# Sample states of mLSTM and RWKV: outputs read from the old states, new states made in the first pass over v, rows of 576 columns

**Profile.** How to read it: one execution, slowest core, us unless ns; L and a number is a source line. 1 busy time by engine, 2 the same in 40 slices (tenths; PEclk the granted TensorE clock), 3 DMA queues, 4 the chain that set the end, 5 groups by cost and what they waited for, 6 DMA issues and landing times. The chain is left out here.

```text
span 4519.4 us, 66811 instructions
## 1 busy us (share of the span) xinstructions
PE 4259.3 (94%) x26027; PEld 3576.2 (79%) x26027; DVE 2877.5 (64%) x4717; ACT 2000.3 (44%) x4180; POOL 1369.1 (30%) x617
## 2 busy tenths in 40 slices
PE   8977789999999999999999877999999999999998
PEld 7954678888887878888879856888888787888887
DVE  4275655888765536666663378588876553666666
ACT  3221223278877732222232223327887773222222
POOL 0000002333343344444440000233335344444443
PEclk9977899999999999999999889999999999999999
DMA  5332225366696665555532431535669666555553
GB/s 176 94 124 67 63 89 103 80 162 180 173 268 183 176 218 198 183 201 188 198 119 85 129 95 43 104 80 161 180 175 268 184 177 214 198 183 202 187 199 115
DMA packets 553453, 703.27 MB, mean 156 GB/s; under 512 B 54362, under 2 KB 457427, under 8 KB 532659
## 3 DMA queue, kind: packets, MB, share of 16 engines
q1 hardware_dynamic: 545540, 681.40, 50.3%
q0 software_dynamic: 4608, 16.78, 1.2%
q10 hardware_dynamic: 2990, 0.82, 0.1%
HBM read 549.44 MB, written 145.01 MB: 154 GB/s over the span
## 5 line engine op out<-in xcount | busy, mean ns | idle before, releaser
L2943 PE MATMUL ps<-h_parts,u_parts 128*128 128x512 f32 x6144 | 1467.5, 396 | 6.5 <-PEq L2377 6.5
L2943 PEld LDWEIGHTS ps<-h_parts,u_parts 128*128 128x128 f32 x6144 | 1145.4, 189 | 259.4 <-POOL u_parts L2330 7.0
L3219 PE MATMUL ps<-w_parts,v_parts 128*128 128x512 f32 x4080 | 938.8, 389 | 0.0
L2330 POOL TENSOR_TENSOR u_parts<-u_turned,u_parts 128x1024 fp32r<-128x1024 f32 x256 | 617.0, 2410 | 952.9 <-ACT u_parts L2325 952.9
L3219 PEld LDWEIGHTS ps<-w_parts,v_parts 128*128 128x128 f32 x4080 | 765.9, 188 | 158.9
L3219 PE MATMUL ps<-first_w,first_v 128*128 128x512 f32 x2064 | 486.1, 391 | 7.2 <-PEq L2867 7.2
L2317 DVE STREAM_TRANSPOSE u_turned<-u_rows 128x1024 f32<-128x1024 f32 x256 | 317.7, 1241 | 265.8 <-POOL u_parts L2330 146.5
L3219 PEld LDWEIGHTS ps<-first_w,first_v 128*128 128x128 f32 x2064 | 390.2, 189 | 89.5 <-issue 8.0
L2852 ACT ACTIVATE onehots<-onehots,choice 128x128 fp32r<-128x128 f32 x1024 | 328.2, 399 | 2.1 <-DVE onehots L2825 2.1
L2856 ACT ACTIVATE onehots<-onehots,choice 128x128 fp32r<-128x128 f32 x1024 | 325.9, 394 | 0.0
L3148 DVE TENSOR_TENSOR w_parts<-w_rows,w_parts 128x512 fp32r<-128x512 f32 x86 | 211.2, 2455 | 157.7 <-ACT w_parts L3143 157.7
(11 more groups left out here) (608 smaller groups left out, 5834.5 us busy)
## 6 DMA issues: line engine op xcount, KB each, us to landing
u_rows<-in_peer_u_dram SPq DMA_DIRECT2D x1024, 128.0 KB, 3.6
u_rows<-in_peer_v_dram SPq DMA_DIRECT2D x86, 1024.0 KB, 4.9
hidden_tiles<-hidden SPq DMA_DIRECT2D x256, 256.0 KB, 2.3
gate_matrices<-h SPq DMA_DIRECT2D x64, 1024.0 KB, 6.4
gates<-gate_matrices SPq DMA_DIRECT2D x32, 2048.0 KB, 7.9
u_turned<-hidden_tiles SPq DMA_DIRECT2D x256, 256.0 KB, 3.5
arena<-in_ada_w_dram SPq DMA_DIRECT2D x48, 1024.0 KB, 6.6
v_rows<-in_peer_v_dram SPq DMA_DIRECT2D x42, 1024.0 KB, 4.9
```

The costliest lines, as they stand in the source:

```text
L2330: s.nc.gpsimd.tensor_tensor(q.uTs[:, (n + 1) % 3, 1], q.uT[:, n % 2], q.uTs[:, (n + 1) % 3, 0].bitcast(F32), ALU.subtract).then_inc(q.u_re ...
L2943: ins = mm(ps[:, n % 2, :], q.uTs[:, (n + 1) % 3, wp, k, :], q.hs[:, xp, k, 0:T], start=k == 0 and (wp, xp) == (0, 0), stop=k == DT - 1 an ...
L3219: ins = nc.tensor.matmul(ps[:, o, :], q.vs[n % 3][:, vp, o * P:(o + 1) * P], q.ws[n % 3][:, wp], start=n == 0 and (vp, wp) == (0, 0), stop ...
```

**Starting point.**

| | before |
|---|---|
| time, median of 3 runs | 4507.43 us (4506.72 to 4509.97) |
| time of the profiled execution | 4521.15 us |
| its span | 4519.4 us |
| PE busy | 4259.3 us (94%) |
| DVE busy | 2877.5 us (64%) |
| ACT busy | 2000.3 us (44%) |
| POOL busy | 1369.1 us (30%) |
| matmuls over u (L2943) | 1467.5 us busy, 6144 of them, in two layers |
| matmuls over v (L3219) | 938.8 + 486.1 us busy, 4080 + 2064 of them |
| granted TensorE clock, mean | 0.961 |

**Reference program.**

```python
# mLSTM, one token: f, i from the gates, m the running maximum
C_new = f * C + i * outer(k, v)
n_new = f * n + i * k
h = (q @ C_new) / max(|q . n_new|, exp(-m))
# RWKV-7, one token: S is value x key
sa = -(S @ kk)
S_new = S * w[None, :] + outer(sa, kk * a) + outer(v, k)
y = S_new @ r
# PEER
gate, experts = top16(h @ w_q @ keys)          # product keys, 8 heads
out = sum(gate * gelu(u[experts] . h) * v[experts])
```

**Change tried.**

1. The mLSTM's sample stage is gone. Its gates, its normalizer and its output are made in the prompt's stage: the output is the read of the old state, by f times q, plus (q . i k) v, so that the new state isn't needed for it. The RWKV masks are made in that stage too.
2. RWKV's sample stage reads from the old state by two rows (kk, and w times r) for two samples at a time; the rest of the output is sums over products of columns. The rows needed for the new states are stored to DRAM.
3. The 16 new states are made in layer 0's pass over v, one in every seven tiles: load the old state and the spread rows to `s.h`, some eight or nine VectorE instructions, store.
4. NP is 576, and buffers are moved to make room: several routing buffers lie in `s.rstd`, others in `s.h` and `s.cols`.

```diff
-NP = 528
+NP = 576
...
     def take_parts(self, s, name, *shape):
-        at, n = self.arena.place(int(np.prod(shape)))
+        used = int(np.prod(shape)) - (NP - N if shape[-1] == NP else 0)
+        at, n = self.arena.place(used)
...
 def mlstm_prompt(s, e):
...
+                if c < 2:
+                    pe.wait_ge(s.ml_asked.sem, s.ml_asked.at(1))
...
+            def sample_reads():
+                for b in range(B):
+                    pe.wait_ge(s.state_loaded[b].sem, s.state_loaded[b].at(16))
+                    for h in range(AH):
+                        mm(ps[CW * h:CW * h + B, 7, 0:P], e.qm[:, h, b, :], e.Cs[:, b * AH + h, :], start=b == 0, stop=False)
+                pe.wait_ge(s.step_dve.sem, s.step_dve.at(2))
+                for h in range(AH):
+                    ins = mm(ps[CW * h:CW * h + B, 7, 0:P], e.dk[:, h, :], e.v[:, TT, at(h)], start=False, stop=True)
+                ins.then_inc(s.step_pe.sem, 1)
...
             ins.then_inc(s.ml_counted.sem, 1)
+            sample_sums()
+            sample_reads()
             read(0)
+            pe.wait_ge(s.step_dve.sem, s.step_dve.at(3))
             for c in range(1, TT):
                 read(c)
                 spread(c - 1)
+            sample_columns()
             spread(TT - 1)
...
             masked(1)
+            sample_rows()
             for c in range(TT):
                 keyed(c)
...
             v.tensor_copy(e.n_out[:, 0:AH], e.n[:, TT - 1, :])
+            sample_ratio()
+            rwkv_masks(s, e, dve)
             inverse(0)
...
-def mlstm_samples(s, e):
...
 def rwkv_samples(s, e):
...
+            for pair in range(B // 2):
+                S = e.S[:, 2 * pair:2 * pair + 2].rearrange("p b a k -> p b (a k)")
...
+                v.tensor_tensor(e.sprod[:], S.unsqueeze(2).to_broadcast([P, 2, 2, 256]),
+                                ps[:, first:first + 2, :].rearrange("p b (i x) -> p b i x", i=2), ALU.mult).then_inc(
+                                    s.step_dve.sem, 1)
+                dve.wait_ge(s.step_dve.sem, s.step_dve.at(2 + pair))
+                link(v.tensor_reduce(e.sa[:, 2 * pair:2 * pair + 2].rearrange("p b i a -> p (b i a)"),
+                                     e.sprod.rearrange("p b i (a k) -> p (b i a) k", k=64), AX, ALU.add))
...
+            e.mods.on_pe(pe, range(SIDE_MODS))
...
+STATES, STATE_STEP, STATE_FIRST = 16, 7, 6
...
+def load_state(s, q, sp, j):
+    place, there = state_place(s, j), q.st_loaded[j % 4].sem
+    if j >= 4:
+        sp.wait_ge(q.st_stored[j % 4].sem, q.st_stored[j % 4].at(state_stores(j - 4)))
+    if j < B:
+        sp.dma_start(place[:, 0:512].rearrange("p (h v) -> p h v", h=AH),
+                     s.io["state_mlstm_C"][0, j].rearrange("h k v -> k h v")).then_inc(there, 16)
+        sp.dma_start(place[:, 512:1024], s.vrow_dram[j:j + 1, 0:512].to_broadcast([P, 512])).then_inc(there, 16)
+        return
...
+def update_state(s, q, dve, j):
...
+        for h in range(AH):
+            ins = v.tensor_scalar(values[:, h], values[:, h], kept[:, 1, at(h)], None, ALU.mult)
+        link(ins)
+        for h in range(AH):
+            ins = v.scalar_tensor_tensor(S[:, h], S[:, h], kept[:, 0, at(h)], values[:, h], ALU.mult, ALU.add)
+        ins.then_inc(q.st_done.sem, 1)
+        return
+    S, b_, kb, decay = (place[:, 256 * i:256 * i + 256].rearrange("p (a k) -> p a k", a=4) for i in range(4))
+    link(v.tensor_tensor(S, S, decay, ALU.mult))
+    for a in range(4):
+        ins = v.scalar_tensor_tensor(S[:, a], b_[:, a], kept2[:, 0, at(a)], S[:, a], ALU.mult, ALU.add)
+    link(ins)
+    for a in range(4):
+        ins = v.scalar_tensor_tensor(S[:, a], kb[:, a], kept2[:, 1, at(a)], S[:, a], ALU.mult, ALU.add)
+    ins.then_inc(q.st_done.sem, 1)
...
 def peer_outputs(s, q, layer):
...
             for n in range(1, NK):
                 gate_rows(s, q, dve, n)
+                for j in range(states):
+                    if n == STATE_FIRST + STATE_STEP * j + 1:
+                        update_state(s, q, dve, j)
                 low_w(s, q, dve, n)
...
-            q.gate = whole("gate", [P, NH, TOPK])
+            spare = s.rstd[:, 0:4 * HK].rearrange("p (a h k) -> p a h k", a=4, h=NH)
+            q.gate, q.ab, pos = spare[:, 0], spare[:, 1:3], spare[:, 3]
```

More of the change, by code:

```diff
@@ L1107, in read, with stabilisers, sample_sums, sample_columns @@
                 ins.then_inc(s.ml_read.sem, 1)
+            def stabilisers():
+                for h in range(AH):
+                    for i, kind in enumerate((0, 2)):
+                        ins = mm(ps[:, 7, (i * AH + h) * B:(i * AH + h + 1) * B], s.sel[:, h, :], rw[:, kind, T:N],
+                                 start=True, stop=True)
+                ins.then_inc(s.step_pe.sem, 1)
+            def sample_sums():
+                pe.wait_ge(s.step_dve.sem, s.step_dve.at(1))
+                for h in range(AH):
+                    ins = mm(ps[0:B, 5, h:h + 1], e.qkw[:, h, :], s.ones[:, 0:1], start=True, stop=True)
+                ins.then_inc(s.step_pe.sem, 1)
+                for h in range(AH):
+                    mm(ps[CW * h:CW * h + B, 6, 0:1], e.nqs[:, h * B:(h + 1) * B], s.ones[:, 0:1], start=True, stop=True)
+                    mm(ps[CW * h:CW * h + B, 6, 1:2], rw[:, 3, T:N], s.ident[:, h:h + 1], start=True, stop=True)
+            def sample_reads():
[4 more added lines that the diff above has]
+                pe.wait_ge(s.step_dve.sem, s.step_dve.at(2))
+                for h in range(AH):
+                    ins = mm(ps[CW * h:CW * h + B, 7, 0:P], e.dk[:, h, :], e.v[:, TT, at(h)], start=False, stop=True)
+                ins.then_inc(s.step_pe.sem, 1)
+            def sample_columns():
+                pe.wait_ge(s.ml_kept.sem, s.ml_kept.at(1))
+                nc.tensor.transpose(ps[:, 0, 0:P], e.srow[:], s.ident[:]).then_inc(s.step_pe.sem, 1)
             def spread(c):
@@ L1191, in _, with sample_rows, sample_ratio @@
             v.memset(e.rest[:], 0.0)
-            v.memset(e.pick[:], 0.0)
+            v.memset(e.count[:], 0.0)
+            v.memset(e.qm[:], 0.0)
+            v.memset(e.dk[:], 0.0)
+            v.memset(e.srow[:], 0.0)
             link(v.tensor_scalar(e.neg[:], s.upper[:], 1e30, -1e30, ALU.mult, ALU.add))
-            link(v.memset(e.pick[:, 3:4], 1.0))
+            link(v.memset(e.count[:, 3:4], 1.0))
+            def sample_rows():
+                hb = lambda ap: ap.rearrange("p (h b) -> p h b", h=AH)
+                k, q, w, decay = e.qkc[:, 4:8, T:N], e.qkc[:, 0:4, T:N], hb(e.sv[:, 0, :]), hb(e.sv[:, 1, :])
+                n = s.cols[:, 3, 64:96].rearrange("p (b h) -> p h b", h=AH)
+                dve.wait_ge(s.step_act.sem, s.step_act.at(1))
+                v.tensor_copy(e.kept[:, 0, :], e.sv[:, 1, :])
+                v.tensor_tensor(hb(e.kept[:, 1, :]), k, w, ALU.mult)
+                v.tensor_tensor(e.qm.rearrange("p h b c -> p h (b c)")[:, :, 0:B * B:B + 1], q, decay, ALU.mult)
+                link(v.tensor_tensor(hb(e.n_new[:]), n, decay, ALU.mult))
+                link(v.tensor_tensor(e.n_new[:], e.n_new[:], e.kept[:, 1, :], ALU.add))
+                v.tensor_tensor(e.qkw[:], hb(e.kept[:, 1, :]), q, ALU.mult)
+                v.tensor_copy(e.n_out[:, AH:AH + AH * B].rearrange("p (b h) -> p h b", h=AH), hb(e.n_new[:]))
+                v.tensor_tensor(hb(e.nqs[:]), hb(e.n_new[:]), q, ALU.mult).then_inc(s.step_dve.sem, 1)
+            def sample_ratio():
+                dve.wait_ge(s.step_act.sem, s.step_act.at(2))
+                r, den = e.scol[:, 1:2], ps[:, 6, 0:1]
+                link(v.scalar_tensor_tensor(r, den, -1.0, e.scol[:, 0:1], ALU.mult, ALU.max))
+                link(v.tensor_tensor(r, r, den, ALU.max))
+                link(v.reciprocal(r, r))
+                for h in range(AH):
+                    some = slice(CW * h, CW * h + B)
+                    ins = v.tensor_scalar(e.srow[some, :], ps[some, 7, 0:P], r[some], None, ALU.mult)
+                ins.then_inc(s.step_dve.sem, 1)
             masked(0)
             masked(1)
+            sample_rows()
             for c in range(TT):
@@ L1217, in _ @@
             done(TT - 1)
+            dve.wait_ge(s.step_pe.sem, s.step_pe.at(4))
+            v.tensor_copy(s.h[:, 0:4, T:N], ps[:, 0, 0:P].rearrange("p (h c) -> p h c", h=AH)[:, :, 0:B])
+        @block.gpsimd
+        def _(pool):
+            block_masks(s, pool, e.bd, (16, 32, 64))
         @block.sync
         def _(sp):
+            for b in range(B):
+                sp.dma_start(e.Cs[:, b * AH:(b + 1) * AH, :],
+                             s.io["state_mlstm_C"][0, b].rearrange("h k v -> k h v")).then_inc(s.state_loaded[b].sem, 16)
+            sp.dma_start(s.vrow_dram[:, 0:512], e.v[0:B, TT, :]).then_inc(s.stored.sem, 16)
             sp.wait_ge(s.ml_carried.sem, s.ml_carried.at(TT))
             sp.dma_start(s.out[2].rearrange("o b h k v -> k (o b h) v"), e.C[:, TT - 1]).then_inc(s.stored.sem, 16)
-            sp.wait_ge(s.stored.sem, s.stored.at(16))
```

(161 more changed lines are left out.)

94 lines of the change are left out of this document (54 added, 40 removed).

**Forecast.** The prediction took TensorE to set the time in the passes over u and v, and a VectorE chain in the sample stages. It summed 27 + 15 + 15 = 57 us less, 4450 us, range 4418 to 4487.

**After the run.** Faster: a run takes 1.5% less time than it did.

The kernel after takes 4441.08 us (median of 4 runs, 4438.03 to 4445.99) where the kernel before takes 4507.08 us beside it: 66 us less, a ratio of 0.9852 with a 95% interval of 0.9836 to 0.9867. The two profiled executions lie further apart, 4519.4 and 4444.3 us of span, 75 us.

The account below looks back on a forecast made before the run.

Parts of the forecast that it names:

- 27 for the mLSTM's sample stage: mLSTM sample stage: its 39 us go entirely, 10 to 14 us return in the prompt's stage, about 27 us remain gained.
- 15 for RWKV's: RWKV's 44 us sample stage: eight rounds become four, some 20 us less, part given back; 15 us gained.
- 15 for the matmuls over u: Passes over u: rows starting at one offset within 256 bytes recover half of 5 ns; 6144 matmuls give 15 us.
- 10 to 14: mLSTM prompt stage: masks, small operations and TensorE's reads of old states put 10 to 14 us back on the path.
- to give some back: RWKV's sample stage: modulation products now follow the rounds and return part of the some 20 us saved; 15 us counted.
- forecast no cost: Pass over v: 16 state updates, one in seven tiles, fit VectorE's waits and buffers let it catch up; no cost.
- 2 us an update: Pass over v: each update an estimated 2 us of VectorE, against its 1.96 us wait in a tile for ScalarE.
- if half goes: Passes over u: if half the 5 ns between 394 and 389 ns goes, 6144 matmuls give 15 us.
- a good or a slow offset of the row: Matmuls over u: rows of 2112 bytes start at four offsets within 256 bytes, of 2304 at one; part of 5 ns.
- The forecast's rival: Matmuls over u: the one offset is the slow one, losing 25 us; no chance of its own, slower overall 0.04.
- The forecast's worst case of 4522 us: Whole kernel: slow offset 25 us, updates holding TensorE 32 us, one sample stage's gain given back; slower overall 0.04.

**Why the prediction was nearly right, and one term of it too small.**

The forecast was 57 us less, in three terms: 27 for the mLSTM's sample stage, 15 for RWKV's, 15 for the matmuls over u. 66 us came by the medians. In the pair of traces that the terms can be held against it was 75, of which the three terms are 28.8, 16.5 and 24.7, together 70. The main cause is that the mLSTM's output no longer waits for the new states, 28.8 us in the stages that this shortens; the faster matmuls over u, 24.7 us, come close behind. The two can't be ranked by whole times: with the mLSTM's stages of before put back alone the kernel took 22 us more, with the rows put back to 528 columns alone 24 us more, each known to 10.

The mLSTM: forecast 27 us, found 28.8, by the traces the largest single cause of the gain. The sample stage of 39 us was for the most part a chain. VectorE scaled the old states (4.42 us) and added the new outer products (8.36 us), and only then could TensorE read the outputs from the new states, for which VectorE waited 12.09 us. VectorE's timeline of before:

```profile
351.60 4.42 DVE L1299 TENSOR_TENSOR arena<-arena 128x4096 f32<-128x4096 f32 x1
356.06 8.36 DVE L1306 SCALAR_TENSOR_TENSOR arena<-ps,arena 128x128 f32<-128x128 f32 x32
376.50 0.19 DVE L1310 SCALAR_TENSOR_TENSOR arena<-ps,arena 128x32 f32<-128x32 f32 x1 [12.09 <-PE ps L1273]
```

Reading the old state and adding the token's own part takes the new state out of the way of the output. About 10 us came back in the prompt stage, which the forecast had as 10 to 14: there VectorE now spends 5.6 us on the masks, the rest was not taken apart, and from the exponents to head norm the kernel takes 59.8 us for 88.6. With the mLSTM's stages of before put back alone this became 89.9 us again.

RWKV's sample stage: forecast 15 us, found 16.5 (44.1 to 27.6 us). Eight rounds of nine VectorE operations of 0.42 us were 31.9 us (449.65 to 481.49); four rounds of a product and a sum of 1.22 us each are 10.0 us (420.94 to 430.92). VectorE's timeline, first and last of the rounds before, then the first round after and what stands ahead of it:

```profile
449.65 0.42 DVE L1728 TENSOR_TENSOR arena<-arena,ps 128x256 f32<-128x256 f32 x1 [4.27 <-PE ps L1709]
...
481.07 0.42 DVE L1738 TENSOR_REDUCE arena<-arena 128x4 f32<-128x256 f32 x1
```

```profile
418.96 2.05 DVE L1743 COPY arena<-ps 8x512 f32<-8x512 f32 x3 [6.42 <-PE ps L1705]
...
420.94 1.20 DVE L1760 TENSOR_TENSOR h<-arena,ps 128x1024 f32<-128x1024 f32 x1
```

That is 21.9 us, of which the stage kept 16.5. The forecast expected the modulation products, which now follow the rounds, to give some back. They account for less than half of the 5.4 us: from the last round to the next stage it is now 5.2 us for 2.9, that is 2.3 more, and 4.12 of the 5.2 are a wait for these products, whose matmuls in turn wait for their weights' DMA. The other 3.1 us of the 5.4 lie ahead of the rounds: the first begins 12.5 us after the stage's start where it began after 9.4, right behind VectorE's copies of the three rows that the new states need (2.05 us). TensorE's timeline of after, near the stage's end:

```profile
433.29 1.07 PE L708 MATMUL ps<-arena,sc 128*32 128x256 f32 x16 [3.07 <-DMA arena<-in_ada_w_dram]
```

The stage of before put back alone took 44.1 us again; the whole kernel was 5 us slower with it, known to about 11.

The pass over v: forecast no cost, found none, 697.8 us before and after with 36.8 us more of VectorE's work in it. The forecast put 2 us an update against a wait of 1.96 us in a tile. The profile shows more than that: an update took about 4.2 us, twice the wait, and yet the pass did not get longer. VectorE's and GpSimd's timelines of after, at one update:

```profile
1618.69 2.46 DVE L3189 TENSOR_TENSOR first_w<-first_rows,first_w 128x512 fp32r<-128x512 f32 x1 [1.96 <-ACT first_w L3184]
1621.08 1.15 DVE L3179 TENSOR_TENSOR w_rows<-u_turned,gates 128x512 f32<-128x512 f32 x1
1622.13 0.89 DVE L3236 TENSOR_SCALAR h<-h,cols 128x128 f32<-128x128 f32 x4
1623.05 3.27 DVE L3239 SCALAR_TENSOR_TENSOR h<-h,cols 128x128 f32<-128x128 f32 x4
1626.24 0.68 DVE L3189 TENSOR_TENSOR w_parts<-w_rows,w_parts 128x512 fp32r<-128x512 f32 x1
```

```profile
1618.22 2.39 POOL L3168 TENSOR_TENSOR first_v<-u_rows,first_v 128x1024 fp32r<-128x1024 f32 x1 [3.10 <-ACT first_v L3162]
1623.61 2.56 POOL L3168 TENSOR_TENSOR v_parts<-u_rows,v_parts 128x1024 fp32r<-128x1024 f32 x1 [3.00 <-ACT v_parts L3162]
```

The low part of the gated rows (L3189) takes 2.46 us in a tile without an update and 0.68 us behind one. In the tile without, it starts at 1618.69 while GpSimd works from 1618.22 to 1620.61, and ends 0.54 us behind GpSimd: most of its 2.46 us is that overlap. In the tile with the update GpSimd works until 1626.17; one of the four operations of L3239 takes 2.48 us instead of about 0.35 and ends at 1626.32, and the low part behind it is quick. So an update of about 4.2 us, some 2 of its own work as forecast and some 2 of hold-up, filled the wait for ScalarE and the time that VectorE would have lost to GpSimd anyway. The tile's low part ended at 1626.92 us, 0.75 us behind GpSimd's end where the tile without an update had 0.54: the update made it late by 0.2 us against GpSimd. The Trainium skill, "SBUF — State Buffer", in "SBUF: two separate sides", states that VectorE with two SBUF inputs and a GpSimd operation that reads SBUF share a pair of ports under an exclusive lock, so that the later of them waits for the earlier one's whole instruction; the trace agrees (2.46 us in the overlap, 0.68 us outside).

The matmuls over u: forecast 15 us, found 24.7 (12.6 and 12.1 us in the two passes). This is the term that was mis-sized, at the step "if half goes". The 5 ns between 394 and 389 ns were 31 us over 6144 matmuls; the forecast gave half of them to the rows' start within 256 bytes, and four fifths of them were that. The median lost all 5 ns and the mean of a tile's 24 some 4 ns, because the first matmuls of most tiles are still slow. With the rows put back to 528 columns alone the median went back to 394 ns and the kernel took 24 us more by its ratio to before. The mechanism was also named loosely. The forecast spoke of a good or a slow offset of the row. Moving the rows of 576 columns by 64 bytes gave 397 ns, moving the weights alone by 64 bytes gave 397 ns, and moving both gave 389 ns: it is the row's offset against the weights' that counts. The forecast's rival, that the one offset is the slow one and loses 25 us against before, was so far off as well: at 397 ns the two passes took 802.6 and 803.0 us with the rows moved, against 800.8 and 800.0 before, 5 us more, and 9 us more with the weights moved (806.3 and 803.4). The forecast's worst case of 4522 us adds that loss and 32 us of held-up TensorE to 4507 and takes off both sample stages' 42 us; with one of them given back in the prompt's stage, as its words say, it would have been 4537 or 4549.

What stays open: 3.8 us in the stages ahead of the passes were gained in the pair of traces without an edit that was tested for them, and the traces are 75 us apart where the medians are 66. Untouched stages differ by as much between single traces: layer 1 up to its pass over u took from 641.8 to 651.6 us in the eight.

**What to carry to other kernels.**

Where an output waits for a new state, work it out from the old state plus the step's own term: the state's update then has no reader in the kernel and can go to any pass that another engine sets. Look for room in such a pass not only in the idle time but also where an operation is long because another engine holds it up; work put in front of it there can cost next to nothing. And compare the mean duration of one matmul between passes of one shape: some 4 ns on each of 6144 was 25 us here, and lay in where the moving rows started against the weights.

**What the runs showed of the hardware that was not expected.**

A matmul of 128x128 weights with 512 columns (float32 data in the kernel's F32R format) takes 389 ns, and one begins every 227 ns, when the moving row and the weights start at the same offset within 256 bytes and enough such matmuls have gone before. It takes 397 ns in the median when one of them is moved by 64 bytes, on the same data in the same order; one then begins every 233 to 234 ns with the rows moved, and every 231 and 236 in turn with the weights moved. The Trainium skill, "SBUF — State Buffer", in "SBUF: two separate sides", says that on the engine side only the pair of ports shared by VectorE and GpSimd causes contention and that TensorE waits for no one. Here the two reads of TensorE itself, weights and rows, are what the offset ties together. If this is a wait of TensorE's, page and measurement differ and the measurement decides; that the weights' load and the row's read meet in the memory is argued from this and not shown. Differences of 128 bytes alone, and other types or lengths, were not run.

After a run of matmuls with other operands the rate comes back only after some matmuls: five in the kernel after (396, 397, 389, 395 and 393 ns, then 389), nine with both tensors moved. In the kernel after, the 20 tiles of layer 0's pass that come right behind another tile have no such start.
